# Weight-sum DMAs around the first FFN, low halves on VectorE, rotary angles within a down projection

**Profiler page.** The page is one execution under the profiler, slowest core; times in us unless marked ns, Lnnn a source line. Parts: engine busy times, 40 slices in busy tenths (PEclk is TensorE's granted clock), DMA queues, the critical chain, the costliest instruction groups (busy, mean ns, idle before and its releaser), DMA issues.

```text
span 2221.2 us, 29106 instructions
## 1 busy us (share of the span) xinstructions
PE 2165.1 (97%) x10940; PEld 1812.4 (82%) x10940; DVE 1353.8 (61%) x2224; ACT 964.1 (43%) x1721; POOL 498.2 (22%) x392
## 2 busy tenths in 40 slices
PE   9999999999999999999779999999999999999998
PEld 6777988888888888887667888999887878888887
DVE  7777344776585775867657684656556774424234
ACT  6876443345332222345556441533445763322223
POOL 1000421333221120345454130100222222101002
PEclk9999999999999999999999999999999999999999
DMA  5332212222365573634551343545333223344332
GB/s 190 95 95 74 79 52 63 70 82 72 119 178 164 146 202 108 172 94 122 168 136 51 98 142 124 171 134 163 103 93 88 77 67 95 102 116 114 102 96 97
DMA packets 105803, 250.67 MB, mean 113 GB/s; under 512 B 34112, under 2 KB 38464, under 8 KB 101056
## 3 DMA queue, kind: packets, MB, share of 16 engines
q1 hardware_dynamic: 99104, 208.44, 31.4%
q0 software_dynamic: 5120, 37.75, 7.1%
q10 hardware_dynamic: 1440, 2.62, 0.4%
HBM read 235.67 MB, written 44.56 MB: 126 GB/s over the span
## 4 chain that ended last, share of the span: by engine, by line
PE 84%; DVE 5%; issue 4%; POOLq 3%; ACT 2%; POOL 1%; DVEq 1%; DMA 0%; SPq 0%; ACTq 0%
PE bank L404 12%; PE bank L405 12%; PE bank L408 12%; PE bank L477 7%; PE bank L480 7%; PE bank L478 7%; PE bank L785 3%; PE bank L789 3%; PE bank L787 3%; PE bank L427 2%; PE bank L426 2%; PE bank L428 2%; PE bank L2241 1%; PE bank L1511 1%; POOLq L2304 1%
## 5 line engine op out<-in xcount | busy, mean ns | idle before, releaser
L320 ACT ACTIVATE b_wh<-b_raw 128x1024 fp32r<-128x1024 f32 (+1 forms) x317 | 327.9, 1035 | 819.6 <-PE bank L408 527.8
L331 DVE TENSOR_TENSOR b_wl<-b_raw,b_wh 128x1024 fp32r<-128x1024 f32 (+2 forms) x274 | 345.1, 1260 | 158.4 <-ACT b_wh L320 156.7
L404 PE MATMUL bank<-b_xh,b_wh 128*128 128x512 f32 x792 | 309.9, 391 | 4.1 <-DVE b_wl L331 4.0
L405 PE MATMUL bank<-b_xl,b_wh 128*128 128x512 f32 x792 | 308.8, 390 | 0.0
L408 PE MATMUL bank<-b_xh,b_wl 128*128 128x512 f32 x784 | 305.8, 390 | 0.0
L927 POOL TENSOR_TENSOR b_yl<-b_arena,b_yh 128x512 fp32r<-128x512 f32 x66 | 109.0, 1652 | 845.9 <-ACT b_yh L690 594.1
L477 PE MATMUL bank<-b_xh,b_wh 128*128 128x512 f32 x712 | 296.8, 417 | 0.4 <-DVE b_wl L331 0.4
L478 PE MATMUL bank<-b_xl,b_wh 128*128 128x512 f32 x712 | 279.3, 392 | 0.0
L480 PE MATMUL bank<-b_xh,b_wl 128*128 128x512 f32 x704 | 276.9, 393 | 0.0
L404 PEld LDWEIGHTS bank<-b_xh,b_wh 128*128 128x128 f32 x792 | 149.0, 188 | 36.9 <-issue 4.9
L405 PEld LDWEIGHTS bank<-b_xl,b_wh 128*128 128x128 f32 x792 | 149.1, 188 | 30.0
(11 more groups left out here) (494 smaller groups left out, 4489.8 us busy)
## 6 DMA issues: line engine op xcount, KB each, us to landing
scr_sums<-in_quarters POOLq DMA_DIRECT2D x18, 1024.0 KB, 9.3
scr_sums<-in_quarters POOLq DMA_DIRECT2D x6, 1536.0 KB, 11.0
b_raw<-scr_sums SPq DMA_DIRECT2D x36, 256.0 KB, 2.9
b_more_raw<-scr_sums SPq DMA_DIRECT2D x36, 256.0 KB, 3.0
b_raw<-in_zga SPq DMA_DIRECT2D x16, 512.0 KB, 3.6
b_raw<-in_c0up SPq DMA_DIRECT2D x16, 512.0 KB, 3.7
b_raw<-in_c1up SPq DMA_DIRECT2D x16, 512.0 KB, 3.8
b_raw<-in_fqk SPq DMA_DIRECT2D x16, 512.0 KB, 4.8
```

The source lines that it names most:

```text
L320: act.activation(panel_hi_lo(n)[0][:, cols], raw_of(n)[:, cols], ACT.Copy).then_inc(w_hi, 1)
L331: dve.tensor_tensor(lo, raw_of(n)[:, cols], hi.bitcast(F32), ALU.subtract).then_inc(w_lo, 1)
L404: pe.matmul(bank[:, :], ph[:, w], hi[:, x, :], start=(k == 0), stop=False)
L405: last = pe.matmul(bank[:, :], ph[:, w], lo[:, x, :], start=False, stop=(n in SIDE_BY_SIDE and k == kt - 1))
```

**Old kernel.**

| | before |
|---|---|
| median time | 2223.44 us (2222.77 to 2224.76) |
| the profiled execution's own time | 2223.06 us |
| its span in the trace | 2221.2 us |
| TensorE matmul busy | 2165.1 us, 97% |
| VectorE busy | 1353.8 us, 61% |
| ScalarE busy | 964.1 us, 43% |
| GpSimd busy | 498.2 us, 22% |

**Reference program.**

```python
# first block, FFN ("c" in the kernel); D_FF = 2816
up = causal_dwconv(hn @ ffn_w_up, ffn_conv_w) + ffn_conv_b
h = h + (silu(f_gate) * f_val) @ ffn_w_down
# second block, layer 0: attention with forget gates ("fox", 16 heads of 64), then its FFN ("s")
s = q @ k.T * scale + (cum[t] - cum[s]); h = h + softmax(masked s) @ v @ w_o
h = h + (silu(xn @ w_gate) * (xn @ w_up)) @ w_down
# layer 1 ("mla"): shared keys and queries turned by rotary angles
ang = positions[..., None] * inv_freq; cos, sin = cos(ang), sin(ang)
```

**Modification.** The 32 moves are issued around the first FFN alone: one before and one after its norm, one per tile within the three up projections, and four after each of the first two. The heads issue none. The low halves of the input sums 0, 4 and 6 go from GpSimd to VectorE, which makes all seven in the order 0, 4, 6, 1, 2, 3, 5, beside tiles 4 to 7. `rope_dve` is cut in two parts, which VectorE works off beside tiles 2 and 3 of `s0dn`, and ScalarE's sine goes beside tile 5 of it.

```diff
@@ -718,6 +718,7 @@
             sem("seven_" + n) for n in ("even_products", "gate_bank_read", "banks_read"))
         s_sums = sem("weight_sums_moved")
         gt, vt, tmp, un, p1 = sg, cv, cg[:, 0:T // 2], cg[:, T // 2:T], take(38 * T, T // 2)
+        HI_ORDER, LO_ORDER = (0, 4, 6, 2, 3, 1, 5), (0, 4, 6, 1, 2, 3, 5)
         SEVEN_BANK = [2, 3, 4, 5, 2, 4, 5]
         sums = nc.dram_tensor("scr_sums", (len(SUMS), SEVEN_PAIRS, P, T), F32, kind="Internal").ap()
 
@@ -764,10 +765,7 @@
                 if half == 0:
                     pe.wait_ge(w_lo, n + 1)
                 if p == 0:
-                    if i in (0, 4, 6):
-                        pe.wait_ge(xs_lo_pool, xs_pool0 + (0, 4, 6).index(i) + 1)
-                    else:
-                        pe.wait_ge(xs_lo_done, xs_lo0 + (1, 2, 3, 5).index(i) + 1)
+                    pe.wait_ge(xs_lo_done, xs_lo0 + LO_ORDER.index(i) + 1)
                 if i == 0:
                     wait(pe, gate0_read, p)
                 if i == 2:
@@ -872,7 +870,7 @@
                 dve.tensor_tensor(out, a, b, op).then_inc(xs_raw, 1)
 
             def lo(i):
-                dve.wait_ge(xs_split, xs_split0 + (0, 4, 6, 2, 3, 1, 5).index(i) + 1)
+                dve.wait_ge(xs_split, xs_split0 + HI_ORDER.index(i) + 1)
                 dve.tensor_tensor(xs_lo[i], xs[i], xs_hi[i].bitcast(F32), ALU.subtract).then_inc(xs_lo_done, 1)
 
             def step(t):
@@ -892,30 +890,19 @@
                 if t == 4:
                     add(xs[5], xs[1], xs[4], ALU.subtract)
                     dve.drain()
-                    lo(1)
-                if t == 5:
-                    lo(2)
-                    lo(3)
-                if t == 6:
-                    lo(5)
-            return {t: lambda t=t: step(t) for t in range(7)}
+                for i in {4: LO_ORDER[0:1], 5: LO_ORDER[1:3], 6: LO_ORDER[3:6], 7: LO_ORDER[6:]}.get(t, ()):
+                    lo(i)
+            return {t: lambda t=t: step(t) for t in range(8)}
 
         def halves_act(act):
 
-            order, need = (0, 4, 6, 2, 3, 1, 5), (4, 8, 8, 9, 10, 11, 12)
+            need = (4, 8, 8, 9, 10, 11, 12)
 
             def split(c):
                 act.wait_ge(xs_raw, xs_raw0 + need[c])
-                act.activation(xs_hi[order[c]], xs[order[c]], ACT.Copy).then_inc(xs_split, 1)
+                act.activation(xs_hi[HI_ORDER[c]], xs[HI_ORDER[c]], ACT.Copy).then_inc(xs_split, 1)
             at = {2: (0,), 3: (1, 2), 4: (3, 4, 5), 5: (6,)}
             return {t: lambda t=t: [split(c) for c in at[t]] for t in at}
-
-        def halves_pool(pool):
-
-            pool.wait_ge(xs_raw, xs_raw0 + 12)
-            for c, i in enumerate((0, 4, 6)):
-                pool.wait_ge(xs_split, xs_split0 + c + 1)
-                pool.tensor_tensor(xs_lo[i], xs[i], xs_hi[i].bitcast(F32), ALU.subtract).then_inc(xs_lo_pool, 1)
 
         def hidden_pool(pool, l, ch, beside={}):
             first, cnt = PAIRS[ch]
@@ -957,8 +944,8 @@
             "consumed rowA gammaA kk A rowQ q_scale qk rowQ_masked gammaQ att qg inverted inverse_set zeros kd T0 T0s Bm "
             "Y Ys Z TU uw uws vn_sum vn S_sum S o osq oss ocoef on oT oF gated".split())
 
-        (xs_raw, xs_raw0), (xs_split, xs_split0), (xs_lo_done, xs_lo0), (xs_lo_pool, xs_pool0), (p1_copied, p1_0) = (
-            (g, GH) for g in (g_kk, g_qk, g_a, g_att, g_qg))
+        (xs_raw, xs_raw0), (xs_split, xs_split0), (xs_lo_done, xs_lo0), (p1_copied, p1_0) = (
+            (g, GH) for g in (g_kk, g_qk, g_a, g_qg))
         i_mean, i_key, i_sq, i_s, i_r, i_acc, i_cs, i_qh, i_z, i_kh, i_kl = (
             sem("idx_" + n) for n in "mean key_steps squares dots relu summed causal q_hi zeros k_hi k_lo".split())
         d_a, d_u, d_w, d_z = (sem("gdn_dma_" + n) for n in "a blocks inverse zeros".split())
@@ -2460,15 +2447,13 @@
                 pool.tensor_scalar(KB_[r].rearrange("p (c t) -> p c t", t=P), rep(ident, NB), 0.0, None, ALU.mult).then_inc(i_z, 1)
             pool.drain()
 
-        def heads_pool(pool, A, beside={}):
+        def heads_pool(pool, A):
             if A.name == "fox":
                 for h_ in range(3):
                     one_hot(pool, h_)
                 decay_pool(pool)
                 project_pool(pool, 0)
             for h_ in range(-1, 17):
-                if h_ in beside:
-                    beside[h_]()
                 if A.name == "fox" and h_ < 0:
                     project_pool(pool, h_ + 2)
                 def y_lo():
@@ -2567,17 +2552,19 @@
             sem("mla_" + n) for n in "angles sines k_rope k_rope0 k_rope_all".split())
         LO, HI64 = slice(0, 64), slice(64, 128)
 
-        def rope_dve(dve):
-
-            dve.wait_ge(s_part, 32)
-            dve.tensor_copy(ang, posi)
-            dve.drain()
-            dve.tensor_scalar(ang, ang, V("freq"), None, ALU.mult)
-            dve.drain()
-            dve.tensor_scalar(ri32, ang, 1.0 / (2.0 * np.pi), None, ALU.mult)
-            dve.drain()
-            dve.tensor_copy(kf, ri32)
-            dve.drain()
+        def rope_dve(dve, part):
+
+            if part == 0:
+                dve.wait_ge(s_part, 32)
+                dve.tensor_copy(ang, posi)
+                dve.drain()
+                dve.tensor_scalar(ang, ang, V("freq"), None, ALU.mult)
+                dve.drain()
+                dve.tensor_scalar(ri32, ang, 1.0 / (2.0 * np.pi), None, ALU.mult)
+                dve.drain()
+                dve.tensor_copy(kf, ri32)
+                dve.drain()
+                return
             for part in (TWO_PI_HI, TWO_PI_LO):
                 dve.scalar_tensor_tensor(out=ang, in0=kf, scalar=-part, in1=ang, op0=ALU.mult, op1=ALU.add)
                 dve.drain()
@@ -2658,10 +2645,14 @@
             index_pool(pool)
 
             dsa_pool(pool)
+            move_sum(pool, 0)
             sum_squares(pool, "wout", 8)
             late_pool(pool, "norm2")
+            move_sum(pool, 1)
             for ch in range(3):
-                hidden_pool(pool, "c", ch, {q: lambda i=PAIRS[ch][0] + q: move_sum(pool, i) for q in range(PAIRS[ch][1])})
+                hidden_pool(pool, "c", ch, {q: lambda i=2 + 12 * ch + q: move_sum(pool, i) for q in range(PAIRS[ch][1])})
+                for i in range(10 + 12 * ch, min(14 + 12 * ch, len(MOVES) * len(PIECES))):
+                    move_sum(pool, i)
             for t in range(8):
                 m = SQ["c2dn"] + 2 * t
                 for k, total in ((0, ssq[:, :]), (1, ssq2)):
@@ -2677,11 +2668,11 @@
                 r_ = row2[:, k * NB:(k + 1) * NB]
                 pool.tensor_tensor(r_, r_, mhalf[:, 0:NB], ALU.pow).then_inc(n_pw, 1)
             fox_zeros(pool)
-            heads_pool(pool, FOX, {h_: lambda i=FT + h_: move_sum(pool, i) for h_ in range(len(MOVES) * len(PIECES) - FT)})
+            heads_pool(pool, FOX)
             sum_squares(pool, "fo", 8)
             late_pool(pool, "fn0")
             for ch in range(3):
-                hidden_pool(pool, "s", ch, {2: lambda: halves_pool(pool)} if ch == 0 else {})
+                hidden_pool(pool, "s", ch)
             sum_squares(pool, "s2dn", 8)
             late_pool(pool, "kvn")
             sum_squares(pool, "ckvsq", 2)
@@ -2736,15 +2727,17 @@
             project_act(act, 0)
             heads_act(act, FOX)
             split_and(act, split_hi, "fo", square_h(act, "fo", "fn0"))
+
+            def sines(n, t, q, r, bank):
+                if t == 5:
+                    act.wait_ge(r_ang, 1)
+                    act.activation(cs, ang, ACT.Sin).then_inc(r_cs, 1)
             act.dma_start(posi, I["pos"].broadcast_to([P, T])).then_inc(s_part, 16)
             for ch in range(3):
                 if ch == 0:
                     hidden_act(act, "s", ch, 4, halves_act(act))
-                if ch == 1:
-                    act.wait_ge(r_ang, 1)
-                    act.activation(cs, ang, ACT.Sin).then_inc(r_cs, 1)
                 seven_act(act, f"s{ch}st")
-                split_and(act, split_hi, f"s{ch}dn", square_h(act, "s2dn", "kvn") if ch == 2 else None)
+                split_and(act, split_hi, f"s{ch}dn", (sines, None, square_h(act, "s2dn", "kvn"))[ch])
 
             def kva_post(n, t, q, r, bank):
 
@@ -2882,9 +2875,15 @@
                 if ch == 0:
                     hidden_dve(dve, "s", ch, "fn0", beside=halves_dve(dve))
                 seven_dve(dve, f"s{ch}st")
-                split_and(dve, split_lo, f"s{ch}dn", add_to_h(dve, "kvn") if ch == 2 else add_to_h(dve), True)
                 if ch == 0:
-                    rope_dve(dve)
+                    add = add_to_h(dve)
+
+                    def with_rope(n, t, q, r, bank):
+                        add(n, t, q, r, bank)
+                        return {2: lambda: rope_dve(dve, 0), 3: lambda: rope_dve(dve, 1)}.get(t)
+                    split_and(dve, split_lo, "s0dn", with_rope, True)
+                else:
```

(1 more changed line is left out.)

**Effect.** The edit saved 2.3% of the run time.

The changed kernel takes 2172.23 us (2170.69 to 2174.83, four runs) against 2224.1 us (2222.77 to 2226.79, four runs). The ratio is 0.9766, with a 95% interval of 0.975 to 0.9783.

A forecast was written before the change was run, and what follows sets the result against it. TensorE, busy 97% of the span, was taken to bound the kernel. The terms 26 (heads) + 5 (low halves) + 6 (angles) - 1 (first FFN) = 36 us gave 2187 us, with a range of 2177 to 2204.

The forecast's parts named there:

- the gain in the heads: Forgetting-attention heads: moving all ten weight-sum DMAs to the first FFN takes eleven intervals to about 9.8 us, gaining 26 us.
- other waits of the heads remain: Forgetting-attention heads: reason given for intervals falling only to about 9.8 us, against 9.2 in heads without a DMA.
- The mechanism: GpSimd in the attention heads: the drain behind a DMA issue waits until the engine has prepared the DMA; gaps 2.87 to 7.18 us.
- Low halves on VectorE: TensorE's 4.0 us wait for a low half of weights: VectorE takes over three subtractions; 4 us gained, and 1 of clock.
- None is stretched any more: VectorE's subtractions, one of which took 3.36 us beside GpSimd: with three more to do, VectorE ends no later.
- Angles within the down projection: TensorE's 4.8 us wait behind the first down projection: two parts fit within it; 5 us gained, and 1 of clock.
- the 3.5 us of room: First down projection: VectorE has about 3.5 us to spare per tile, so two parts of the angles fit.
- The cost in the first FFN: First FFN: it takes ten more DMAs of 1 to 1.5 MB, which may cost 1 us.
- The fear that the moves would starve the weight panels: First FFN: 1 us lost for each of 68 panels, heads' gaps having another cause; some 2280 us, chance of slower 0.03.

**Why the time fell by 52 us and not by 36.**

**The main cause** is that GpSimd no longer issues DMAs among the attention heads. In its head loop every step starts with a drain. Behind a DMA that GpSimd issued itself, the drain lasted until that DMA had landed: a move issued at 1073.90 landed 11.4 us later, the trace's record of the drain ends at 1085.33, and GpSimd's next step began at 1085.71. That step makes part of the operands of the scores, VectorE may refill its source only behind it, and so TensorE stood still. With only the ten moves taken out of the heads and issued around the first FFN, and the rest of the kernel as before, the time was 2184.11 us against 2226.07 (ratio 0.9813), and by comparing each matmul's start with that of the same matmul in the other trace the heads were 40.4 us shorter. With ten plain 1.5 MB copies, issued by GpSimd, put back into the heads of the changed kernel it went from 2172.23 to 2190.73 us. The same copies issued by ScalarE cost nothing that the run shows (2173.07 us), and half the bytes in as many packets, issued by GpSimd, cost 3.4 us (2175.64) where the full copies cost 18.5. No run leaves the drain out; that it is the drain is shown by its own records, which in 30 heads with such a DMA end 0.08 or 0.09 us behind the landing.

**The prediction named this hole, its place, and the drain, and sized it too small; that is the step that missed.** It put the gain in the heads at 26 us (eleven intervals from 12.1 to 9.8 us, which is 25.3), and it was 40.3; with 40 in that place its sum gives 50 us and a time of about 2173. Two errors made it. I divided 120.9 us by ten, but between the low half at 1034.94 and the one at 1155.82 lie nine intervals (1047.59, 1058.62, 1069.65, 1085.71, 1101.08, 1113.45, 1128.77, 1139.87 between them), so the heads took 13.4 us and not 12.1. And I let the pace fall only to 9.8 us "since other waits of the heads remain", where the untouched heads in the same trace already ran at 9.2; all heads run at 9.17 now. The ten intervals from the low half at 1022.77 to the one at 1155.82 took 13.3 us each, and from 13.3 to 9.2 they give 41 us. The window over the heads (1020 to 1160) held nearly the same number: 30.6 us of idle TensorE and 7% of 140 us of clock, 40.4 together. (Another estimate: the window's 538 matmuls take 101.1 us at the pace of the changed kernel, 745 in 140 us, so 38.9 of its 140 were lost.) The prediction wrote both parts down and then did not add them. The clock's share came back without anything of its own being done: TensorE's granted clock in the heads was 0.93 of full before, with four stretches at the 1.2 GHz level behind the waits, 20.5 us together, and is 1.00 (2.4 GHz) now that it no longer stands still.

**The mechanism was half right.** The prediction said that the drain waits until GpSimd has *prepared* the DMA. The gaps end 0.17 to 0.46 us behind the *landing*, for accumulating moves, plain moves and half-size copies alike. This did not change the sum, which was taken from the pace of the heads, but it changes what one would do: a DMA that lands sooner helps, and one with half the bytes in as many packets did (9.53 us per head against 11.25). That the moves do no harm of this kind around the first FFN was right: the last of them has landed at 940.5, and GpSimd's next drain begins at 973.

**Low halves on VectorE: right in kind, 4.7 us against 5.** In the kernel before, GpSimd worked 8.5 us on three low halves of the input sums, during which VectorE's low half of a weight panel took 3.36 us (from 1285.13) and TensorE waited 4.0:

```profile
1278.91 8.50 POOL L918 TENSOR_TENSOR b_seven_lo<-b_arena,b_seven_hi 128x1024 fp32r<-128x1024 f32 x3 [1.16 <-DVE b_arena L872]
```

In the changed kernel that panel's takes 1.22 and TensorE's waits there are 1.25 us, and 0.24 at the next part. "None is stretched any more" was too strong: one of VectorE's low halves still takes 2.32 us, where GpSimd makes a low half of the products beside it. That the sum came so near is in part luck: 1.5 us of waits stayed that it had put at nothing, and TensorE's clock gave back more than the 1 us put for it (3.4 us at the 1.2 GHz level behind the old wait, by my estimate 1.7 us). The Trainium skill, in "SBUF — State Buffer", section "SBUF: two separate sides", says that a VectorE operation with two SBUF inputs and a GpSimd one that reads SBUF take turns at a shared port pair, one blocking the other for its whole instruction. By that rule 3.36 in the place of 1.22 us is a wait and not slow work, and the trace agrees as far as it goes: the stretched rows are those beside a GpSimd tensor operation, and this one ended 1.08 us behind the last of GpSimd's three (1288.49 and 1287.41).

**Angles within the down projection: right in kind, 7.7 us against 6.** TensorE waited 4.8 us behind the projection, and that is gone. The other 2.9 us go with the clock, which stood at 0.87 of full over the 17 us around the wait and at 0.98 over the 75 behind (6.8 us at the 1.2 GHz level, so 3.4 us by my estimate); I had put 1 us for it. The last operation of the second part ends at 1324.1 us, just as the next tile's sum begins (1324.03, in step with the sums behind it, which come every 5.4 us), so the 3.5 us of room were used up and no more.

**The cost in the first FFN: 2.1 us against 1 in the profiled run,** and 0 to 1.4 in the other kernels, with the same order of moves there. TensorE waits 1.05 us at 880.20 and 0.48 at 942.69 for a low half of weights there; what delayed these is open. The fear that the moves would starve the weight panels did not come true: in the densest stretch (70 us from 860) the DMA share rose to 0.78 and TensorE was still busy 68.95 of them. Added up with 2.4 us that the profiled run lost in its first 62 us, where nothing was changed, the terms are 40.3 + 4.7 + 7.7 - 2.1 - 2.4 = 48.2 us, as the two traces laid over each other have it.

**What to carry to other kernels.**

A DMA issued from GpSimd is cheap in the issue (0.55 to 0.9 us here) and dear at the next drain of that engine, which here lasted until the landing. Put such DMAs where GpSimd has no drain ahead for as long as they fly, or issue plain ones from another engine. The eight moves out of 32 that go from one sum to another, and eight more that copy, are plain; the other 16 accumulate. The Trainium skill, in "DMA: Bandwidth & Descriptors", section "SWDGE vs HWDGE vs iDMA", says that accumulation during a DMA needs GpSimd as issuer; no run here tried it from elsewhere.

To size the removal of a stall, take the whole hole from a window over the stage, idle time plus (1 - granted clock) times its length (here 40.4 us for a measured 40.3; it counts an idle moment at the lower clock twice, so it is an estimate), and doubt any pace that differs from the undisturbed one in the same trace. And count intervals, not marks.

**What the runs showed of the hardware that was not expected.**

- GpSimd's drain behind its own DMA ended 0.08 or 0.09 us behind the landing, which came 10.9 to 11.6 us after the issue for 1.5 MB accumulated in HBM, 6.6 to 8.0 for 1.5 MB copied, 4.7 to 6.6 for 0.75 MB. A tensor operation between the DMA and the drain ran at once.
- The same rows cut to 512 and 128 bytes moved in 48 and 32 packets in the place of 208.
- Ten copies of 1.5 MB that take the DMA share of the heads from 0.21 to 0.51 did not slow TensorE at all (138.63 and 138.65 us busy of 140).
